# A woven decoder step: the order of the work at the start of segment 0

**Profile.** How to read it: one execution, slowest core, us unless ns; L and a number is a source line. 1 busy time by engine, 2 the same in 40 slices (tenths; PEclk the granted TensorE clock), 3 DMA queues, 4 the chain that set the end, 5 groups by cost and what they waited for, 6 DMA issues and landing times.

```text
span 2384.5 us, 35872 instructions; the slowest of 8 cores (2348.9 to 2384.5 us)
## 1 busy us (share of the span) xinstructions
PE 1928.3 (81%) x11110; PEld 1028.6 (43%) x11278; DVE 1235.9 (52%) x2643; ACT 1109.2 (47%) x2250; POOL 526.2 (22%) x829
## 2 busy tenths in 40 slices
PE   3667588796778788787878898788988898989986
PEld 1344345563444445465534343343334443444432
DVE  7665367523554553775346553764355534654452
ACT  2231354723544522557257753355366634674351
POOL 3713013110221211131103321221122321322110
PEclk9775789997989889999989999899999999999998
DMA  6364756864646478667667658668865665764785
GB/s 138 55 154 103 159 114 119 167 109 95 107 98 137 85 175 163 125 127 159 118 150 125 99 102 168 112 130 156 149 109 91 116 115 89 121 118 81 133 150 123
DMA packets 166952, 294.56 MB, mean 124 GB/s; under 512 B 35680, under 2 KB 106464, under 8 KB 165216
## 3 DMA queue, kind: packets, MB, share of 16 engines
q0 software_dynamic: 58176, 211.84, 53.3%
q1 hardware_dynamic: 108592, 80.43, 11.8%
HBM read 471.72 MB, written 31.72 MB: 211 GB/s over the span
## 4 chain that ended last, share of the span: by engine, by line
PE 45%; DVE 15%; DMA 13%; ACT 12%; issue 10%; POOL 2%; SPq 1%; DVEq 1%; ACTq 0%; another core or an unknown queue 0%; POOLq 0%
PE ps L410 9%; PE ps L388 7%; PE ps L428 6%; PE ps L628 5%; PE ps L2292 5%; DMA arena<-wd 4%; DMA arena<-wc 2%; DMA arena<-wgu 2%; ACT arena L468 1%; PE ps L2283 1%; DVE arena L341 1%; DMA ret_s<-xT 1%; PE ps L1587 1%; PE ps L1041 1%; DVE arena L518 1%
## 5 line engine op out<-in xcount | busy, mean ns | idle before, releaser
L388 PE MATMUL ps<-arena 128*128 128x512 bf16 (+1 forms) x1714 | 372.1, 365 | 28.5 <-DVE arena L341 10.4
L428 PE MATMUL ps<-arena 128*128 128x512 bf16 (+1 forms) x1735 | 358.5, 355 | 38.4 <-DVE arena L495 34.7
L410 PE MATMUL ps<-arena 128*128 128x512 bf16 (+1 forms) x1737 | 333.3, 346 | 22.8 <-DMA arena<-wd 20.7
L388 PEld LDWEIGHTS ps<-arena 128*128 128x128 bf16 x1760 | 176.7, 104 | 185.0 <-issue 60.5
L428 PEld LDWEIGHTS ps<-arena 128*128 128x128 bf16 x1760 | 172.5, 101 | 185.8 <-issue 62.1
L410 PEld LDWEIGHTS ps<-arena 128*128 128x128 bf16 x1760 | 173.7, 99 | 172.9 <-issue 29.0
L2292 PE MATMUL ps<-arena 128*128 128x512 bf16 (+1 forms) x947 | 201.1, 357 | 54.8 <-DVE arena L341 21.3
L518 DVE SCALAR_TENSOR_TENSOR arena<-arena,consts_sb 128x512 f32<-128x512 f32 x176 | 138.0, 784 | 197.6 <-ACT arena L468 196.9
L253 POOL DMA_DIRECT2D arena<-wgu x176 | 96.3, 548 | 532.2 <-PE ps L428 444.0
L458 ACT COPY arena<-ps 128x512 f32<-128x512 f32 (+1 forms) x220 | 109.3, 497 | 176.2 <-PE ps L388 174.6
L468 ACT ACTIVATE arena<-ps,consts_sb 128x512 f32<-128x512 f32 (+1 forms) x220 | 157.9, 718 | 52.1 <-DVE arena L495 51.2
(11 more groups left out here) (271 smaller groups left out, 2920.5 us busy)
## 6 DMA issues: line engine op xcount, KB each, us to landing
arena<-wgu POOLq DMA_DIRECT2D x176, 512.0 KB, 6.8
arena<-wd POOLq DMA_DIRECT2D x88, 512.0 KB, 7.4
arena<-wc POOLq DMA_DIRECT2D x64, 512.0 KB, 7.0
arena<-wab POOLq DMA_DIRECT2D x40, 512.0 KB, 7.4
arena<-wo POOLq DMA_DIRECT2D x32, 512.0 KB, 9.3
xT<-xp SPq DMA_DIRECT2D x6, 2048.0 KB, 14.1
xT<-hg SPq DMA_DIRECT2D x32, 256.0 KB, 6.1
hg_s<-xT SPq DMA_DIRECT2D x32, 256.0 KB, 5.1
```

The costliest lines, as they stand in the source:

```text
L388: ins = nc.tensor.matmul(K.ps[u % 2][:, 0:wd], lhsT=w[:, 0, k, :], rhs=L.hT[:, k, c0:c0 + wd], start=k == 0, stop=k == KT - 1)
L410: ins = nc.tensor.matmul(K.ps[b][:, 0:wd], lhsT=w, rhs=L.actT[:, f, c0:c0 + wd], start=f == 0, stop=f == FT - 1)
L428: ins = K.nc.tensor.matmul(K.ps[2 + u % 2][:, 0:wd], lhsT=w[:, 1, k, :], rhs=L.hT[:, k, c0:c0 + wd], start=k == 0, stop=k == KT - 1)
```

**Starting point.**

| what | value |
|---|---|
| time, median of 3 runs | 2386.74 us (2381.87 to 2557.18) |
| the profiled execution: its time, its span on the slowest core | 2386.18 us, 2384.5 us |
| spans of the 8 cores | 2348.9 to 2384.5 us |
| PE busy | 1928.3 us (81%) |
| DVE busy | 1235.9 us (52%) |
| ACT busy | 1109.2 us (47%) |
| POOL busy | 526.2 us (22%) |
| chain that ended last, by engine | PE 45%, DVE 15%, DMA 13%, ACT 12%, issue 10% |
| PE busy from 0 to 40, 60 to 80, 160 to 200 us | 4.78, 10.60, 13.55 us |

**Computes.**

```python
def _trunk(x, pos, s5_re, s5_im, ret, hg, conv, p):
    ...
    for layer in range(DEPTH):                       # DEPTH = 2
        h = _rmsnorm(x, p['norm_mix'][layer])
        if layer % 2 == 0:
            y, r, im, st = _ab_mixer(h, ...)         # S5 + retention
        else:
            y, st = _hgrn_mixer(h, ...)
        x = x + y.astype(x.dtype)
        h = _rmsnorm(x, p['norm_ffn'][layer])
        y, buf = _conv_ffn(h, conv[layer], ...)
        x = x + y.astype(x.dtype)
    x = _rmsnorm(x, p['norm_final'])

def _s5(u, s_re0, s_im0, lam_re, lam_im, log_dt, b_re, b_im, c_re, c_im, d_skip, glu_w, glu_b):
    dt = jnp.exp(log_dt.astype(F32))[:, None]
    mag = jnp.exp(lam_re * dt)
    ang = lam_im * dt
    ab_re, ab_im = mag * jnp.cos(ang), mag * jnp.sin(ang)
    nr, ni = ab_re - 1.0, ab_im
    den = lam_re * lam_re + lam_im * lam_im
    f_re = (nr * lam_re + ni * lam_im) / den
    f_im = (ni * lam_re - nr * lam_im) / den
    bb_re = f_re[..., None] * b_re - f_im[..., None] * b_im      # Bbar
    bb_im = f_re[..., None] * b_im + f_im[..., None] * b_re
    bu_re = jnp.einsum('blgh,gph->blgp', ug, bb_re)
    bu_im = jnp.einsum('blgh,gph->blgp', ug, bb_im)
    ...                                              # complex scan of s = Abar s + bu, y = Re(C s) + D u
    y = jax.nn.gelu(y.reshape(bsz, l, S5_WIDTH))
    out = y * jax.nn.sigmoid(y @ glu_w.astype(F32) + glu_b.astype(F32))
```

**Modification.**

- The first norm (A, segment 0) is taken span by span: squares, sums, rstd and hT of the first 288 columns, then of the second 288. Other norms of this kind keep their order. In the norm ahead of the FFN, hT is written span by span where there are two spans (segment 0).
- At the start GpSimd waits for the first span of x before it issues weight slots 0 and 1, and for the second span and the sample columns before slots 2 to 4. Before, 0 and 1 were issued at once, 2 to 4 after the first large product.
- VectorE's Bbar (from `nr` to `bb16`) goes to the tick of the last rotated column (col 11). The copies of Abar^4 and Abar^8 that outlive the setup are now computed directly beside the powers, mag8 is written to its place by ScalarE, and Us is zeroed first.
- GpSimd runs one step of its tables at the start, waits until the rotary angles are folded, and then runs four.
- SyncE's 8 small transfers that build T go two to a tick, at rs 6 to rs 9, instead of all at it 0; the save of the S5 tables goes from V 0 to yk 3; the load of segment 1's x goes from ge to rf, behind the last retention sequence.

```diff
@@ -286,17 +286,27 @@
 NORM_TICKS = 6
+def norm_parts(kind, seg, half):
+
+    if kind == "A" and seg == 0:
+        return [(k, half) + spans(seg)[half] for k in range(KT)]
+    return [(k, ci, c0, n) for k in range(4 * half, 4 * half + 4) for ci, (c0, n) in enumerate(spans(seg))]
+
+
 def norm_act(K, kind, seg, L):
+    first = kind == "A" and seg == 0
     for i in range(NORM_TICKS):
+        if i == 1 and first:
+            rstd_act(K, L.rs[:, 0:288], K.ps[B3][:, 0:288], kind, seg, 0)
         if i < 2:
-            for k in range(4 * i, 4 * i + 4):
-                for ci, (c0, n) in enumerate(spans(seg)):
-                    norm_in(K, K.act, kind, seg, k, ci)
-                    K.nc.scalar.activation(out=L.sq[:, k, c0:c0 + n], in_=x_of(K, seg)[:, k, c0:c0 + n], func=AF.Square).then_inc(
-                        K.S["m_sq"](kind, seg, k, ci), 1)
+            for k, ci, c0, n in norm_parts(kind, seg, i):
+                norm_in(K, K.act, kind, seg, k, ci)
+                K.nc.scalar.activation(out=L.sq[:, k, c0:c0 + n], in_=x_of(K, seg)[:, k, c0:c0 + n], func=AF.Square).then_inc(
+                    K.S["m_sq"](kind, seg, k, ci), 1)
         if i == 3:
             for ci, (c0, n) in enumerate(spans(seg)):
-                rstd_act(K, L.rs[:, c0:c0 + n], K.ps[B3 - ci][:, 0:n], kind, seg, ci)
+                if ci > 0 or not first:
+                    rstd_act(K, L.rs[:, c0:c0 + n], K.ps[B3 - ci][:, 0:n], kind, seg, ci)
         yield
@@ -312,11 +322,10 @@
         if i == 0:
             K.pe.wait_ge(K.S["ready"], "ones")
         if 1 <= i < 3:
-            for ci, (c0, n) in enumerate(spans(seg)):
-                for k in range(4 * i - 4, 4 * i):
-                    K.pe.wait_ge(K.S["m_sq"], kind, seg, k, ci)
-                    ins = K.nc.tensor.matmul(K.ps[B3 - ci][:, 0:n], lhsT=K.onesb, rhs=L.sq[:, k, c0:c0 + n], start=k == 0, stop=k == KT - 1)
-                if i == 2:
+            for k, ci, c0, n in sorted(norm_parts(kind, seg, i - 1), key=lambda p: p[1]):
+                K.pe.wait_ge(K.S["m_sq"], kind, seg, k, ci)
+                ins = K.nc.tensor.matmul(K.ps[B3 - ci][:, 0:n], lhsT=K.onesb, rhs=L.sq[:, k, c0:c0 + n], start=k == 0, stop=k == KT - 1)
+                if k == KT - 1:
                     ins.then_inc(K.S["m_sum"](kind, seg, ci), 1)
         yield
@@ -327,12 +336,11 @@
 def norm_dve(K, kind, seg, L):
     for i in range(NORM_TICKS):
         if i >= 4:
-            for k in range(4 * i - 16, 4 * i - 12):
-                for ci, (c0, n) in enumerate(spans(seg)):
-                    K.dve.wait_ge(K.S["m_rs"], kind, seg, ci)
-                    norm_in(K, K.dve, kind, seg, k, ci)
-                    out = x_of(K, seg) if kind == "Y" else L.hT
-                    norm_h_dve(K, seg, NORM_W[kind], out, L.rs, k, c0, n).then_inc(K.S["m_h"](kind, seg, k, ci), 1)
+            for k, ci, c0, n in norm_parts(kind, seg, i - 4):
+                K.dve.wait_ge(K.S["m_rs"], kind, seg, ci)
+                norm_in(K, K.dve, kind, seg, k, ci)
+                out = x_of(K, seg) if kind == "Y" else L.hT
+                norm_h_dve(K, seg, NORM_W[kind], out, L.rs, k, c0, n).then_inc(K.S["m_h"](kind, seg, k, ci), 1)
         yield
@@ -681,12 +689,13 @@
         yield
     for i in range(3):
         if i > 0:
-            for k in range(4 * i - 4, 4 * i):
-                for ci, (c0, wd) in enumerate(sp):
-                    K.dve.wait_ge(K.S["n_rs"], n, ci)
-                    if n > 0 and k == 0:
-                        K.dve.wait_ge(K.S["f_up"], n - 1, FT - 1, len(spans(FFN[n - 1][0])) - 1)
-                    norm_h_dve(K, seg, 1 if kind == "A" else 3, K.F.hT, K.F.rs, k, c0, wd).then_inc(K.S["n_h"](n, k, ci), 1)
+            half = [(k, i - 1) for k in range(KT)] if len(sp) == 2 else [(k, 0) for k in range(4 * i - 4, 4 * i)]
+            for k, ci in half:
+                c0, wd = sp[ci]
+                K.dve.wait_ge(K.S["n_rs"], n, ci)
+                if n > 0 and k == 0:
+                    K.dve.wait_ge(K.S["f_up"], n - 1, FT - 1, len(spans(FFN[n - 1][0])) - 1)
+                norm_h_dve(K, seg, 1 if kind == "A" else 3, K.F.hT, K.F.rs, k, c0, wd).then_inc(K.S["n_h"](n, k, ci), 1)
         yield
@@ -782,6 +791,10 @@
         tt(u[3], low[1], base[0], M)
         tt(L.pw[0][:, lo:lo + n, :], u[0], u[1], B)
         tt(L.pw[1][:, lo:lo + n, :], u[2], u[3], A, "pw", lo)
+        if n > 1:
+            keep = K.p4 if n == 2 else K.p8
+            v.tensor_tensor(out=keep[0], in0=u[0][:, n - 1], in1=u[1][:, n - 1], op=B).then_inc(S["v_s5"]("keep", n), 1)
+            do(v.tensor_tensor(out=keep[1], in0=u[2][:, n - 1], in1=u[3][:, n - 1], op=A), "keep", n + 1)
     p_re, p_im = L.cosA, L.sinA
     for i in range(3):
         q_re, q_im = L.sq8[i]
@@ -791,6 +804,25 @@
         tt(L.t1, p_re, p_im, M)
         do(v.tensor_scalar(out=q_im, in0=L.t1, scalar1=2.0, scalar2=None, op0=M), "sq8", i)
         p_re, p_im = q_re, q_im
+
+
+def s5_bbar_dve(K, L):
+    nc, S = K.nc, K.S
+    v, V = nc.vector, K.dve
+    M, A, B = ALU.mult, ALU.add, ALU.subtract
+    n_chain = [0]
+
+    def do(ins, *key):
+        if not key:
+            n_chain[0] += 1
+            key = ("b", n_chain[0])
+        chained(V, S["v_s5"], ins, *key)
+
+    def tt(out, a, b, op, *key):
+        do(v.tensor_tensor(out=out, in0=a, in1=b, op=op), *key)
+
+    lre, lim = L.sp[:, 0:16], L.sp[:, 16:32]
+    ab_re, ab_im = L.pw[0][:, 1, :], L.pw[1][:, 1, :]
     do(v.tensor_scalar(out=L.nr, in0=ab_re, scalar1=-1.0, scalar2=None, op0=A))
     tt(L.t1, lre, lre, M)
     tt(L.t2, lim, lim, M)
@@ -815,11 +847,6 @@
     tt(L.bb[1], w[0], w[1], A)
     for ri in range(2):
         do(v.tensor_copy(out=L.bb16[ri], in_=L.bb[ri]), "bb16", ri)
-    for ri in range(2):
-        v.tensor_copy(out=K.p8[ri], in_=L.pw[ri][:, 8, :]).then_inc(S["v_s5"]("keep", ri), 1)
-        v.tensor_copy(out=K.p4[ri], in_=L.pw[ri][:, 4, :]).then_inc(S["v_s5"]("keep", 2 + ri), 1)
-    v.tensor_copy(out=K.mag8, in_=L.mag8).then_inc(S["v_s5"]("keep", 4), 1)
-    v.memset(L.Us, 0.0).then_inc(S["v_s5"]("keep", "us0"), 1)
 def s5_x_dve(K, L, i):
@@ -849,7 +876,7 @@
     nc.scalar.activation(out=L.dt, in_=L.sp[:, 32:48], func=AF.Exp).then_inc(S["cos"]("mag", "dt"), 1)
     K.act.wait_ge(S["v_s5"], "lre_dt")
     nc.scalar.activation(out=L.mag, in_=L.tmp, func=AF.Exp).then_inc(S["cos"]("mag", "mag"), 1)
-    nc.scalar.activation(out=L.mag8, in_=L.tmp, func=AF.Exp, scale=8.0).then_inc(S["cos"]("mag", "mag8"), 1)
+    nc.scalar.activation(out=K.mag8, in_=L.tmp, func=AF.Exp, scale=8.0).then_inc(S["cos"]("mag", "mag8"), 1)
     sin_cos_act(K, L.sinA, L.cosA, L.r, L.tmp3, ("s5",))
@@ -963,11 +990,11 @@
     K.nc.scalar.copy(out=L.KA[0:16, 4 * q:4 * q + 4, g2, :], in_=K.ps[3][0:16].rearrange("p (a b) -> p a b", a=4)).then_inc(K.S["s_it"]("k", i), 1)
-def s5_t_sp(K, L):
+def s5_t_sp(K, L, i):
     K.sp.wait_ge(K.S["s_it"], "k", 7)
     K.sp.wait_ge(K.S["p_s5"], "T")
-    for e in range(8):
+    for e in range(2 * i, 2 * i + 2):
         K.nc.sync.dma_start(out=L.T[16 * e:16 * e + 16, :, 0:16 * (e + 1)],
                             in_=L.KA[0:16].rearrange("p a b n -> p (a b) n")[:, :, 16 * (7 - e):128]).then_inc(K.D["t_in"](e), 16)
@@ -1928,6 +1955,7 @@
 def a_dve(K, n):
     v, S, L, seg = K.nc.vector, K.S, K.M[n], MIX[n][1]
     if seg == 0:
+        v.memset(L.Us, 0.0).then_inc(S["v_s5"]("keep", "us0"), 1)
         K.dve.wait_ge(K.D["s5p_in"])
         s5_setup_dve(K, L)
         K.dve.wait_ge(K.D["consts_in"])
@@ -1942,6 +1970,8 @@
             rope_dve(K, L, seg)
         elif kind == "col" and i >= 4:
             rotate_dve(K, n, i)
+            if seg == 0 and i == 11:
+                s5_bbar_dve(K, L)
         elif kind == "V":
             if seg == 0 and i == 0:
                 K.dve.wait_ge(S["v_s5"], "X", 1)
@@ -1981,12 +2011,9 @@
     last = len(spans(seg)) - 1
     setup = s5_setup_pool(K, L) if seg == 0 else None
     if seg == 0:
-        for i in range(2):
-            next(setup)
-        wait_x(K, K.pool, 0, 0, 1)
-        for i in range(2, MRING):
-            mix_load_pool(K, 0, i)
-        for i in range(3):
+        next(setup)
+        K.pool.wait_ge(S["v_trig"], "rope", 0, "fold")
+        for i in range(4):
             next(setup)
     yield
     yield from norm_idle(K)
@@ -2040,12 +2067,13 @@
                 shuffle_s_sp(K, L)
         elif kind == "it" and i == 0:
             s5s_sp(K, L)
-            s5_t_sp(K, L)
         elif kind == "rs":
             rets_store_sp(K, L, i)
             if i + RSLOTS < NSS:
                 rets_load_sp(K, L, i + RSLOTS)
-        elif kind == "V" and seg == 0 and i == 0:
+            if 6 <= i < 10:
+                s5_t_sp(K, L, i - 6)
+        elif kind == "yk" and seg == 0 and i == 3:
             s5_save_sp(K, L)
         elif kind == "V" and seg > 0 and i < 2:
             s5_v_load_sp(K, L, seg, i + 2)
@@ -2058,8 +2086,8 @@
             unshuffle_sp(K, L, seg)
             if seg > 0:
```

(14 more changed lines are left out.)

**After the run.** New time over old: 0.9931, so faster.

The changed kernel takes 2377.36 us (median of 20 runs, 2363.79 to 2508.56), the kernel before 2391.11 us (20 runs). In some executions of either kernel the cores of one die run at a lower granted clock and take some per cent longer, so the ratio is taken over the others: 0.9931, 95% interval [0.9912, 0.9951]. That is 16.5 us less (0.0069 x 2391), between 11.7 and 21.0. The prediction said 30 us.

What follows compares the result with a forecast made beforehand. Slot 0's delays were taken to go straight into the end, through GpSimd's tables before the g weights' load and VectorE's waits on SyncE. 10 + 7 + 12 + 3 - 2 = 30 us off 2386.74 gave 2357 us, range 2338 to 2378.

Steps and rivals of the forecast that it cites:

- the move of x: SyncE, end of segment 0's retention: loading segment 1's x behind the last sequence gains about 12 us.
- the front: Slot 0's start: earlier norm and angle fold bring the g weights' load from 92.38 to about 82, gaining 10 us.
- the FFN's hT: Norm ahead of the FFN, segment 0, both layers: writing hT span by span gains about 3 us together.
- the T transfers: SyncE, retention in slot 0: spreading the eight small T transfers that hold back retention's store gains about 7 us.
- the table save: SyncE, slot 0: saving the S5 tables at yk 3 may take 2 us back.
- hT of the first norm near 30 us, the fold of the rotary angles near 37: Slot 0, VectorE: with Bbar behind the rotations and the norm by spans, hT finishes near 30, the fold near 37.
- GpSimd's chain after the fold: Slot 0: five products, then seven, three loads and first rotation tables put the g weights' load near 82, gaining 10 us.
- The strongest way to the other side: Slot 0: GpSimd products collide with VectorE's rotations, g weights come later, the save stalls the last retention sequences; 2400 us.

**Why the prediction was right and wrong.**

The time fell by 16.5 us (0.9931 [0.9912, 0.9951]), where 30 were forecast. The place and the sign were right: all of it is made in the first 290 us, and the later slots carry it on without giving it back by more than the runs resolve (18.6 us at the next mixer's norm, 12.5 on the mean of the cores' spans in the profiled execution, 16.5 by the ratio). Of the five terms one was nearly right and four were not. Against the 30 us, at the next mixer's norm 5.6 us are missing from the move of x, 3.9 from the front, 2.5 from the FFN's hT and 1.1 from the T transfers, the table save is 2.7 better, and 1.0 is lost on the way.

**Main cause.** The norm ends 18.5 us earlier and the rotary angles are folded 22.8 us earlier, yet only 6.7 us of it reach the first retention sequence. TensorE waits there for the g weights, and their load stands in GpSimd's program behind twelve large products (2.25 to 2.81 us each) and the first part of the rotation tables; it is issued 7.2 us earlier. In all eight kernels run, the first retention sequence starts 22.2 to 23.8 us after that load. With one step of the tables, some 12 us, put behind the load, the load came 9.4 us earlier and the sequence 8.9. With the twelve products left out, the load came 24.5 us earlier, the sequence 24.6, the FFN's first hT 25.2, and the ratio fell to 0.9793 [0.9762, 0.9825]. That the products now begin only at the fold is not what costs: with that wait taken out the load came 1.7 us earlier, because GpSimd then stood 7.83 and 5.50 us waiting for TensorE. The rest of the gain, 13.1 us at the FFN's hT when made alone, is SyncE's order of transfers.

Point by point:

- *hT of the first norm near 30 us, the fold of the rotary angles near 37.* Right: 28.3 and 36.0.
- *GpSimd's chain after the fold brings the load of the g weights near 82 us, 10 us gained of 17.* The mechanism was right and the term too large: the load came at 85.0, 7.2 us earlier, and 6.1 us stayed. The first freed slot was filled at 49.6 (50 forecast), so the error lies behind it: the chain from there took 35.4 us, not 32. On the slowest core the seven products and the loads between them took 22.2 us where 20 were put, and the tables up to the load 13.2 where 12 were put, though the trace of before had shown 13.3. The step also looked only at the load. The same chain has an end on which VectorE waits too: with that load brought forward by 9.4 us, the first retention sequence came 8.9 us earlier, but the chain's last operation came 3.3 us later, VectorE then stood 8.20 us for it, and 3.1 us were left at the FFN's hT. An earlier load alone did not carry its gain through.
- *Spreading SyncE's eight T transfers gives 7.* The seventh step of the retention loop (sequence 6 to sequence 7) gained 5.9 us. Nearly right; a wait of 2.38 us remains on the slowest core.
- *Moving the load of segment 1's x behind the last retention sequence gives 12.* This step failed most: it gave 6.4 us (from sequence 14 to 15 VectorE takes 7.7 us instead of 14.1). The whole wait was read as x's, while SyncE's unshuffle of y, 8 stores and a wait for them, stood ahead of the same store. With the unshuffle moved behind the store of sequence 14 as well, the step from 14 to 15 took 1.9 us, so the forecast's 12 us of wait could be removed; but the FFN's hT came no earlier (261.1 us against 260.5), because the gate then waited 12.62 us for y. By the landing of y, some 3 us more (an estimate) is all that the rest of the wait was worth.
- *The save of the S5 tables, put later, takes 2 back.* Not seen: from sequence 7 to sequence 14, where it stands in both kernels, the changed kernel takes 68.2 us, before 68.9. No run moved the save alone.
- *The FFN's hT span by span, in both layers, gives 3.* It gave about 0.5 at the first FFN: 18.1 us are saved at the first of the 16 tiles and 18.6 at the last, as VectorE no longer stops for 0.40 us after the first tile. The step missed that every slot but the first starts with a fence at which each engine waits for the last step of the others. TensorE began the FFN 0.8 us after the last tile in both kernels (286.9 and 268.2 us on the mean), so the order of the tiles could not let it begin sooner. The same fence stands ahead of the second layer's FFN; no run takes this part alone.

These terms give 6.1 + 5.9 + 0.7 + 6.4 = 19.1 us at sequence 15; 1 us is lost up to the FFN's hT and 0.5 comes back after it.

*The strongest way to the other side*, that GpSimd's products collide with VectorE's rotations and the load of the g weights comes later instead of earlier, was half true. They do collide: the rotations took 44.2 us instead of 30.1, and 22.7 without any product. But the collisions are paid for wherever the products stand. With the products started as soon as their data was there, beside the norm instead of the rotations, the norm took 17.31 us instead of 6.96, the fold came 15.6 us later, the rotations took 28.3 us, and the load moved by 1.7 us only. Holding the products back until the fold is thus neither what gained nor what lost; ratios of 0.9899 [0.9871, 0.9927] and 0.9931 [0.9912, 0.9951] do not separate the two, and 1.8 us at the FFN's hT is all that the traces show.

The traces agree on this with the Trainium skill, page "SBUF — State Buffer", section "Who interferes with whom": a VectorE instruction with two SBUF inputs contends with a GpSimd instruction that reads SBUF, and one with a single SBUF input outside the 2-port modes does not. Of the rotation's three kinds, the product that reads PSUM and one SBUF tile stays at 0.44 to 0.46 us throughout, and the two that read two SBUF tiles take 0.45 us or little more alone, and 2.50 and 3.17 us beside a product. The page adds that a tensor_scalar can enter a 2-port mode and then contend; the fold's tensor_scalar of 128x576 took 3.37 us beside a product and 0.46 alone.

What stays open: how much of the 25 us that the products cost would come back if they ran on another engine, as they were left out and not moved; and how those 25 us divide between GpSimd's own time and the stretching of VectorE.

**What to carry to other kernels.**

Before crediting an earlier start, find the one serial chain that everything downstream waits for, and take both its middle (a load issued between computations) and its end: the gain is what moves the part of that chain that is waited for last. A wait on a store behind an engine that issues in order belongs to everything that stands ahead of that store; list all of it, and then ask what the delayed item itself feeds. Before an order of tiles is changed so that a consumer can start sooner, look for a fence between the two. Where cores of one execution differ by 2%, compare the starts of the same instruction over all cores instead of the page of the slowest.

**What the runs showed of the hardware.**

The same kernel's 8 cores ended 52 us apart in one execution (2335.0 to 2387.0 us), with granted clocks of 0.914 and 0.904, though at the first FFN's hT they were still within 6 us of each other (257.6 to 263.5 us). TensorE was at the lower of its two levels (1.2 GHz) for 145.9 us of the first 300 on the mean of the cores, for 128.6 before and for 154.9 with SyncE's moves taken back (granted clock 0.76, 0.79 and 0.74 over that stretch). Little of the missing gain is seen in the clock: from the issue of the g weights' load to the first retention sequence it is 22.8 us before and 23.3 after, and with the load put forward 8.9 us were gained at the same granted clock of 0.76.

GpSimd's products held VectorE up by whole instructions. Beside five GpSimd products of 2.3 to 2.6 us, five of the norm's sixteen tiles took 2.50 to 2.86 us and the other eleven 0.51 to 0.52. The sixteen together went from 6.96 to 17.31 us, 10.35 us more for 12.2 us of products, while the products themselves took 4.81, 2.64 and 4.71 us (two, one and two of them), about as in the run of the change (4.65, 2.81 and 4.71). It was VectorE that paid.
